# Smaller groups of rows between dot and add in the background PEER, and its rows shared out anew

## The diff under test

- Gelu and weighting go per 2 rows, and a row is added 2 rows behind its dot (`LAG`), no longer 4. The ring of 8 buffers and the rule for fetching stay.
- GpSimd copies 16 indices at once, in the middle of the 16 rows before, and not 4 just ahead of their rows.
- In the route stage of group 1 the scores of tile 0 are made first, head by head, kept on the chip, and VectorE ranks them there; the background then opens with the 5 parts that remain.
- The sums of pairs are made for two heads at a time, behind those heads' keys.
- `shares` is set anew: in group 2 project 60 to 68, local 27 to 23, prompt 47 to 34, mix 19 to 18, route 28 to 27; in group 3 project 67 to 74, local 31 to 27, prompt 54 to 38, sum 88 to 95. The limits stay at 224 and 608 rows in all.
- The first 4 rows after the fronts are fetched from indices already staged, before the wait for the last route stage.

```diff
 GATE_W = 256
 ROWS = 4
 UNITS = PH * TOPK // ROWS
+DOUBLES = 2 * UNITS
+LAG = 2
 NEW = NSEQ * NQ
...
 
         @block.tensor
         def _(pe):
+            def first_scores(u):
+
+                if u == 0:
+                    pe.wait_ge(keys_loaded, 16)
+                pe.wait_ge(query_kept, per_unit * (u + 1))
+                if u >= 4:
+                    pe.wait_ge(bg.peer.first_scored, u - 3)
+                for i in range(2):
+                    c = u % 4 * 512 + i * NK
+                    last = pe.matmul(score_ps[:, c:c + NK], queries[:, 2 * u + i, 0:P], keysT[:, 2 * u + i, :],
+                                     start=True, stop=True)
+                last.then_inc(first_ready, 1)
+
             for j, (u, b, c) in enumerate(jobs):
                 c0, n = chunks[c]
...
                 for half in range(2):
-                    if n:
+                    if n == 1 and ranking:
+                        pe.wait_ge(bg.peer.first_scored, 2 * half + 6)
+                    elif n:
                         pe.wait_ge(score_kept, 2 * n + half - 1)
                     for hp in range(half * PH, (half + 1) * PH):
                         last = pe.matmul(score_ps[:, hp * NK:(hp + 1) * NK], queries[:, hp, n * P:(n + 1) * P],
...
+            def first_keep(u):
+
+                act.wait_ge(first_ready, u + 1)
+                act.activation(ranked[:, 2 * u:2 * u + 2, :],
+                               score_ps[:, u % 4 * 512:u % 4 * 512 + 2 * NK].rearrange("p (a n) -> p a n", a=2),
+                               ACT.Copy).then_inc(bg.peer.first_scored, 1)
+
...
+            if ranking:
+                first_keep(7)
+                bg.open(act)
+                done = 1
+            for n in range(done, tiles):
                 s_stored.wait_free(act, n % 2)
                 for half in range(2):
...
+                bg.rank(v)
 
 
 def attend_sample(nc, block, sem, dr, bg, side):
...
             best = [peer.best[:, h, p, lo:lo + 8] for p in range(2)]
             besti = [peer.besti[:, h, p, lo:lo + 8] for p in range(2)]
             self.wait_round_before()
-            if h == 0 and lo == 0:
-                v.wait_ge(peer.score_loaded, 16 * self.tile + 16)
+            if isinstance(self.tile, int) and self.tile == 0:
+                if lo == 0:
+                    v.wait_ge(peer.first_scored, h + 1)
+                    apart(v, peer.dr["unwaited"])
+            elif h == 0 and lo == 0:
+                v.wait_ge(peer.score_loaded, 16 * self.tile)
                 apart(v, peer.dr["unwaited"])
             v.max(best[0], score[0])
             self.end_round(v.max(best[1], score[1]))
...
+    def pairs(self, h0):
+
+        v, peer = self.v, self.peer
+        heads, wide = slice(h0, h0 + 2), [P, 2, TOPK, TOPK]
         self.wait_round_before()
-        self.end_round(self.v.tensor_tensor(
-            peer.cand, peer.best[:, :, 0, :].unsqueeze(3).to_broadcast(wide),
-            peer.best[:, :, 1, :].unsqueeze(2).to_broadcast(wide), op=ALU.add))
+        self.end_round(v.tensor_tensor(
+            peer.cand[:, heads], peer.best[:, heads, 0, :].unsqueeze(3).to_broadcast(wide),
+            peer.best[:, heads, 1, :].unsqueeze(2).to_broadcast(wide), op=ALU.add))
         yield
-
-    def pairs(self, h0):
...
 
-PARTS = [("keys", h) for h in range(PH)] + [("sums",)] + [("pairs", h) for h in range(0, PH, 2)] + \
+PARTS = [part for h in range(0, PH, 2) for part in (("keys", h), ("keys", h + 1), ("pairs", h))] + \
     [("lookup", 0), ("lookup", 1), ("experts",), ("share",), ("total",)]
 LATE = 3 * UNITS // 4
-ROUNDS = {("sums",): 1, ("lookup", 0): 5, ("lookup", 1): 3, ("experts",): 1}
-ROUNDS.update({part: 5 for part in PARTS if part[0] in ("keys", "pairs")})
+ROUNDS = {("lookup", 0): 5, ("lookup", 1): 3, ("experts",): 1}
+ROUNDS.update({part: 5 for part in PARTS if part[0] == "keys"})
+ROUNDS.update({part: 6 for part in PARTS if part[0] == "pairs"})
+
+RANKED = sum(part[0] in ("keys", "pairs") for part in PARTS)
 
 
 def spread(first):
...
-        def fetch(pool, m, k, slot):
-
-            b = slot % 2 * ROWS + k
-            pool.wait_ge(self.added, ROWS * m + ROWS + k + 1)
+        copies = self.TKN // self.HALF + 1
+
+        def stage(pool, half, place):
+
+            pool.tensor_copy(self.staged[place][:], self.index[:, bass.ds(half * self.HALF, self.HALF)])\
+                .then_inc(self.staging, 1)
+
+        def half_rows(pool, n, i, place):
+
+            half = 2 * i + place
+            pool.wait_ge(self.staging, copies * n + half + 1)
             apart(pool, dr["unwaited"])
-            pool.indirect_dma_start(
-                out=self.row[b][:], out_offset=None, in_=dr["peer_uv"],
-                in_offset=bass.IndirectOffsetOnAxis(ap=self.staged[slot][:, k:k + 1], axis=0)
-            ).then_inc(self.row_loaded[b], 16)
-
-        def units(pool, n, i):
-
-            for s in range(self.BLOCK):
-                m = n * UNITS + i * self.BLOCK + s
-
-
-                pool.tensor_copy(self.staged[s][:], self.index[:, bass.ds((i * self.BLOCK + s) * ROWS, ROWS)])\
-                    .then_inc(self.staging, 1)
-                pool.wait_ge(self.staging, m + 1)
-                for k in range(ROWS):
-                    fetch(pool, m, k, s)
+            for at in range(self.HALF):
+                b = at % (2 * ROWS)
+                pool.wait_ge(self.added, self.TKN * n + self.HALF * half + at + ROWS + 1)
+                apart(pool, dr["unwaited"])
+                if at == 2 * ROWS:
+                    stage(pool, half + 1, 1 - place)
+                pool.indirect_dma_start(
+                    out=self.row[b][:], out_offset=None, in_=dr["peer_uv"],
+                    in_offset=bass.IndirectOffsetOnAxis(ap=self.staged[place][:, at:at + 1], axis=0)
+                ).then_inc(self.row_loaded[b], 16)
+
+        def both_halves(pool, n, i):
+            for place in range(2):
+                half_rows(pool, n, i, place)
 
...
 
-    def scalar_unit(self, act, n, j, before, following):
-
-        m = n * UNITS + j
-        act.wait_ge(self.dotted, ROWS * m + 3 * ROWS)
-        c = slice(ROWS * j, ROWS * (j + 1))
+    def scalar_pair(self, act, n, q):
+
+        act.wait_ge(self.dotted, ROWS * UNITS * n + 2 * q + 2 + 2 * ROWS)
+        c = slice(2 * q, 2 * q + 2)
         act.activation(self.coef[:, c], self.hid[:, c], ACT.Gelu_apprx_tanh).then_inc(self.gelued, 1)
-        if j == 0 and before:
+
+    def scalar_row(self, act, n, row, before, following):
+
+        worked = False
+        if row % 2:
+            self.scalar_pair(act, n, row // 2)
+            worked = True
+        if row == LAG - 1 and before:
             self.finish_tile(act, n - 1)
             self.store_tile(act, n - 1, n)
-        if j == 2 and before:
+            worked = True
+        if row == 3 * ROWS - 1 and before:
             act.wait_ge(self.y_stored, 16 * n)
             act.sem_inc(self.out_free, 1)
-        if following and ("share",) in following.get(j, []):
+        if row % ROWS == ROWS - 1 and following and ("share",) in following.get(row // ROWS, []):
             self.exp_shares(act, n + 1)
-        if j == UNITS - 1 and following:
+        if row == UNITS * ROWS - 1 and following:
             self.load_x1(act, n + 1)
+        return worked
 
     def finish_tile(self, act, n):
         self.dve.wait(act, n, "var")
...
 
+    def weigh_pair(self, v, n, q):
+        v.wait_ge(self.gelued, DOUBLES * n + q + 1)
+        c = slice(2 * q, 2 * q + 2)
+        v.tensor_tensor(self.coef[:, c], self.coef[:, c], self.share[:, c], op=ALU.mult).then_inc(self.weighted, 1)
+
     def weigh(self, v, n, j):
-        v.wait_ge(self.gelued, UNITS * n + j + 1)
+        v.wait_ge(self.gelued, DOUBLES * n + 2 * j + 2)
         c = slice(ROWS * j, ROWS * (j + 1))
-        v.tensor_tensor(self.coef[:, c], self.coef[:, c], self.share[:, c], op=ALU.mult).then_inc(self.weighted, 1)
+        v.tensor_tensor(self.coef[:, c], self.coef[:, c], self.share[:, c], op=ALU.mult).then_inc(self.weighted, 2)
 
     def add(self, v, n, j, k):
         b = j % 2 * ROWS + k
         if j == 0 and k == 0:
             v.wait_ge(self.y_set, n + 1 if self.units_of(n) == UNITS else n + 2)
-        if k == 0:
-            v.wait_ge(self.weighted, UNITS * n + j + 2)
+        if k % 2 == 0:
+            v.wait_ge(self.weighted, DOUBLES * n + 2 * j + k // 2 + 2)
         v.wait_ge(self.added, ROWS * UNITS * n + ROWS * (j + 3) + k)
         col = ROWS * j + k
         v.scalar_tensor_tensor(out=self.y[:], in0=self.row[b][:, D:2 * D], scalar=self.coef[:, col:col + 1], in1=self.y[:],
...
+    def add_behind(self, v, n, row):
+
+        pn, prow = (n, row - LAG) if row >= LAG else (n - 1, UNITS * ROWS + row - LAG)
+        if prow % 2 == 0:
+            self.weigh_pair(v, pn, prow // 2)
+        self.add(v, pn, prow // ROWS, prow % ROWS)
+
     def vector_step(self, v, n, j, k, before, following):
 
```

(153 more changed lines are left out.)

## What the kernel has to compute

```python
def block(xb):                                   # PEER, 128 tokens
    q = einsum('td,de->te', xb, wq).reshape(128, 8, 2, 128)
    s = einsum('thpc,hpnc->thpn', q, subkeys)
    s1, i1 = top_k(s[:, :, 0], 16)
    s2, i2 = top_k(s[:, :, 1], 16)
    cand = s1[..., :, None] + s2[..., None, :]   # 16 x 16 sums of each head
    cidx = i1[..., :, None] * 128 + i2[..., None, :]
    top, sel = top_k(cand, 16)
    idx = take_along_axis(cidx, sel)             # (cand, cidx: last two axes flattened)
    g = softmax(top)
    hid = einsum('thkd,td->thk', u_tab[idx], xb)
    act = g * gelu(hid)
    return einsum('thk,thkd->td', act, v_tab[idx])
```

## The kernel as it stood

| what | value |
|---|---|
| median of 3 runs | 4620.91 us |
| profiled execution, its own time | 4610.23 us |
| its span in the trace | 4608.5 us |
| granted TensorE clock, mean | 0.845 |
| busy: PE, DVE, ACT, POOL | 3316.7, 2964.2, 967.6, 1403.3 us |
| front of group 1 / groups 2 and 3 / rows after the fronts, by the trace | about 0-500 / 500-3325 / 3325-4608 us |
| DMA | 1579.67 MB, mean 343 GB/s |
| gathered rows, queue q0 | 1151.42 MB |

### Its profile

One profiled execution on the slowest core, in us unless ns is written; L12 is line 12 of the kernel. 1 busy time (PEld: TensorE's weight loads), 2 busy tenths in 40 slices (PEclk: granted clock), 3 DMA queues, 4 the chain that ended last, 5 costly groups with the idle time before them and its releaser, 6 DMA issues. The chain is left out here.

```text
span 4608.5 us, 38091 instructions
## 1 busy us (share of the span) xinstructions
PE 3316.7 (72%) x10704; PEld 1751.4 (38%) x10704; DVE 2964.2 (64%) x5704; ACT 967.6 (21%) x1941; POOL 1403.3 (30%) x1280
## 2 busy tenths in 40 slices
PE   8779886457968896555454549977767777778776
PEld 7467653344535343343111113433423333333332
DVE  0112278996876878997555557878586766756754
ACT  1110111342211011344232222211111111111111
POOL 0000023332332234332222223333244444444542
PEclk9889997668989997677667669988979999989988
DMA  5344489888998999778999998999889999999987
GB/s 205 127 145 188 156 323 391 299 307 328 399 391 348 355 369 390 282 260 303 391 407 410 404 375 332 360 393 351 320 349 420 421 421 420 421 421 421 421 357 327
DMA packets 312714, 1579.67 MB, mean 343 GB/s; under 512 B 36727, under 2 KB 96299, under 8 KB 156014
## 3 DMA queue, kind: packets, MB, share of 16 engines
q0 software_dynamic: 158288, 1151.42, 62.4%
q1 hardware_dynamic: 123710, 377.41, 21.5%
q10 hardware_dynamic: 30560, 49.03, 2.9%
HBM read 1526.49 MB, written 50.99 MB: 342 GB/s over the span
## 5 line engine op out<-in xcount | busy, mean ns | idle before, releaser
L1717 POOL DMA_INDIRECT peer_row<-in_peer_uv,peer_staged x608 | 764.7, 1258 | 1814.9 <-DVE peer_y L1924 1738.0
L1908 DVE SCALAR_TENSOR_TENSOR peer_row<-peer_row,peer_x 128x1024 f32<-128x1024 f32 x608 | 740.9, 1219 | 184.7 <-DMA peer_row<-in_peer_uv,peer_staged 159.6
L1924 DVE SCALAR_TENSOR_TENSOR peer_y<-peer_row,peer_coef,peer_y 128x1024 f32<-128x1024 f32 x608 | 777.5, 1279 | 0.0
L2088 PE MATMUL tail_y<-peer_row,tail_diag 128*128 128x512 f32 x960 | 477.0, 655 | 202.4 <-ACT tail_diag L2101 202.4
L2088 PE MATMUL tail_y<-tail_row,tail_diag 128*128 128x512 f32 x960 | 468.5, 647 | 129.7 <-ACT tail_diag L2101 129.7
L279 PE MATMUL pr_b<-pr_xT,pr_w 128*128 128x256 f32 (+2 forms) x1152 | 384.4, 497 | 62.6 <-DMA pr_w<-in_w_in 36.9
L891 PE MATMUL gs_gp<-gs_xT,gs_w 128*128 128x256 f32 (+2 forms) x1152 | 395.1, 497 | 43.5 <-DMA gs_w<-in_w_gate 21.5
L2088 PEld LDWEIGHTS tail_y<-peer_row,tail_diag 128*128 128x128 f32 x960 | 195.8, 209 | 482.8 <-issue 272.6
L2049 POOL DMA_INDIRECT peer_row<-in_peer_uv,tail_staged x240 | 272.7, 1136 | 327.7 <-PE tail_y L2088 253.5
L2049 POOL DMA_INDIRECT tail_row<-in_peer_uv,tail_staged x240 | 278.5, 1160 | 293.8 <-PE tail_y L2088 245.2
L2088 PEld LDWEIGHTS tail_y<-tail_row,tail_diag 128*128 128x128 f32 x960 | 193.9, 206 | 403.5 <-issue 231.6
(11 more groups left out here) (214 smaller groups left out, 4075.9 us busy)
## 6 DMA issues: line engine op xcount, KB each, us to landing
sa_kc<-in_cache_k SPq DMA_DIRECT2D x128, 512.0 KB, 13.4
sa_vc<-in_cache_v SPq DMA_DIRECT2D x128, 512.0 KB
pr_w<-in_w_in SPq DMA_DIRECT2D x27, 2048.0 KB, 10.9
gs_w<-in_w_gate SPq DMA_DIRECT2D x36, 1024.0 KB, 9.1
rt_w<-in_w_q SPq DMA_DIRECT2D x24, 1024.0 KB, 8.8
gs_w<-in_w_br SPq DMA_DIRECT2D x24, 512.0 KB, 6.2
gs_w<-in_w_br SPq DMA_DIRECT2D x12, 1024.0 KB, 8.6
mx_w<-in_w_out SPq DMA_DIRECT2D x12, 1024.0 KB, 11.1
```

Source lines behind the costliest of these rows:

```text
L1717: pool.indirect_dma_start(out=self.row[b][:], out_offset=None, in_=dr["peer_uv"], in_offset=bass.IndirectOffsetOnAxis(ap=self.staged[slot] ...
L1908: v.scalar_tensor_tensor(out=self.row[b][:, 0:D], in0=self.row[b][:, 0:D], scalar=1.0, in1=self.x1[:], op0=ALU.mult, op1=ALU.mult, accum_o ...
L1924: v.scalar_tensor_tensor(out=self.y[:], in0=self.row[b][:, D:2 * D], scalar=self.coef[:, col:col + 1], in1=self.y[:], op0=ALU.mult, op1=AL ...
L2088: done = pe.matmul(part[:], diag[r % (2 * ROWS)][:], row[place(j, k)][:, D + hf * 512:D + (hf + 1) * 512], start=j == start and k == 0, st ...
```

## Expected

The prediction took VectorE to bound the local and prompt stages and transfers the rows after the fronts. Its terms, 92 - 7 - 10 = 75 us saved, gave 4545 us, range 4495 to 4595.

## On the chip

Change in run time: -1.2%.

The kernel after took 4566.57 us (median, 4559.17 to 4574.77); the kernel before, run beside it, 4619.85 us. The ratio is 0.9883, 95% interval 0.9863 to 0.9904: 53 us or 1.2% faster. The profiled executions have spans of 4608.5 and 4557.4 us.

What follows compares the result with a forecast made beforehand.

Steps and rivals of the forecast that it cites:

- the prompt and local stages get shorter: Local and prompt stages of groups 2 and 3: 37 rows fewer at 2.50 us of VectorE, 92 us, nearly all on the path.
- the price of the rows in the stages that took them in: Group 2's project: 8 more steps, no cost counted; group 3's project, sum and route: about 20 rows more, 10 us.
- the earlier fetch counts nothing: Buffers fetched two rows earlier shorten the idle before the dots (152.9 us for gathers and x1); nothing counted.
- early ranking as mere room: Group 2's project: 13 opening parts moved to the first route, where VectorE is idle, against 8 more steps; no gain counted.
- The way to the other side: Late Gelus double the weighting's idle (122.4 us) and, with transfers slowed in project, give about 4670 us; chance of slower 0.09.
- The weighting's 7 us: Weighting runs twice as often, 152 more of 0.157 us, a third in stages VectorE limits: some 7 us come back.
- The sum of 75 us: Whole kernel: 92 us from the rows taken out, less 7 for weighting and 10 for group 3's added rows.

## Afterwards

### Why the time lay in the range and the reasons were only half right

**The main cause.** Most of the 53 us come from the row transfers: they begin earlier in the second group's project stage and run fuller from there on. Two parts of the change do this. With tile 0 ranked in the first route stage, the first gather goes out at 559.6 us and not at 612.3; with the ranking put back into project the kernel took 4605.24 us against 4566.57, 39 us more, and that stage alone was 42 us longer. From the first gather to its end the stage lasts 223 us, and 212 with the ranking put back, at 420 and 419 GB/s with full queues: the transfers set its end, and a later first gather moves it. With the add 2 rows behind the dot a buffer comes free two rows sooner; with the lag of 4 put back the kernel took 4597.85 us, 31 us more. With the lag of 2 kept, but each fetch held back by two rows, it took 4611.68 us. So it is the earlier fetch that pays and not the order of the adds.

Each part with the other undone gains 28 us (ranking) and 21 us (lag) on the kernel before, timed beside it at 4626.23 us; together that is about the whole. Both of these kernels still hold the rest of the change. Of that, the first four rows after the fronts, fetched early, may be worth some 6 us: the rows after the fronts took 1280 us before and 1274 after, and 1273 to 1275 in every kernel that keeps this part. Gelu by 2 rows and the copies of 16 indices were not tried alone. The mean granted TensorE clock is no rival: the kernel after with the rows as before ran at 0.842 to 0.849 and took 4567.62 us, the kernel before beside it at 0.840 to 0.850.

**How the wait looks.** Windows of 40 us over the second group's project stage, before and then after:

```profile
540.00:580.00 40.00, 39.08 (x115) 22.88 (x116) 30.81 (x151) 4.71 (x8) 0.00 (x0) 0.93 0.40 147
580.00:620.00 40.00, 35.87 (x111) 20.60 (x109) 26.97 (x59) 2.97 (x6) 6.63 (x10) 1.00 0.51 192
620.00:660.00 40.00, 33.52 (x97) 19.43 (x98) 28.52 (x66) 5.95 (x12) 12.15 (x12) 0.91 1.01 416
660.00:700.00 40.00, 37.76 (x103) 19.30 (x103) 27.92 (x51) 3.14 (x8) 16.01 (x14) 1.00 1.01 410
```

```profile
540.00:580.00 40.00, 38.87 (x111) 22.70 (x112) 19.35 (x24) 7.16 (x10) 9.58 (x11) 0.91 0.67 264
580.00:620.00 40.00, 35.81 (x104) 20.68 (x103) 35.92 (x78) 3.49 (x12) 17.23 (x13) 0.91 1.02 425
620.00:660.00 40.00, 32.68 (x94) 17.94 (x93) 32.64 (x66) 3.49 (x12) 15.27 (x12) 0.96 1.01 423
660.00:700.00 40.00, 34.72 (x96) 18.62 (x95) 34.74 (x72) 3.50 (x12) 17.56 (x13) 0.96 1.02 427
```

The last two numbers are the DMA share and the rate. Before, the queues stand at 0.40 and 0.51 while VectorE ranks, and no row can be gathered until it has. After, they are full from 580 us on, at 423 to 427 GB/s and not 410 to 416. The Trainium skill, in "DMA: Bandwidth & Descriptors", section "Measured (HBM→SBUF, 128 partitions, SWDGE, issued from GpSimd)", gives 425 GB/s for one core with transfers of 16 MB, and 341 with 1 MB. The trace comes to the first figure with gathers of 1 MB, several under way at once: 427 GB/s at most in these windows.

**Right: the prompt and local stages get shorter.** The prediction took 37 rows of 2.50 us (a dot and an add) out of them, 92 us. With the rows alone moved in the kernel before, these stages got 94 us shorter, so this term was right. From before to after they gave 38 + 38 = 76 us, and 83 us when the kernel after is set against itself with the old rows (681 us there, 598 after).

**Wrong: that this is the gain.** The kernel after with every stage's rows put back as they were took 4567.62 us, the time of after; the kernel before with the new rows took 4622.34 us beside 4626.23, no difference that can be told. The step that failed is the price of the rows in the stages that took them in. For the second group's project the prediction counted VectorE's steps (8 more, with 13 opening parts of tile 0 moved to a stage where VectorE is idle) and put nothing; but these are 21 rows more to transfer. For the third group it saw a DMA share of 0.94 in project, found that the rows would fit in VectorE but hardly in the queues, and put 10 us. Against the same kernel with the old rows they cost 42 us in project of the second group, 25 in project and 23 in the sum of the third: 90 us and not 10. In the first of these the queues are full at 422 GB/s, so a row of 1.05 MB costs by estimate 1.05 MB / 422 GB/s = 2.5 us there, as much as its dot and add cost in the prompt stage: the move exchanges one full resource for another. For 21 rows the estimate gives 52 us, for 42 measured. That VectorE, by ScalarE's waits for the dots, ended the project stage was a rival reason, and it fell: with most columns of the adds of the first 60 rows left out VectorE was busy 52 us less and the stage kept its 242 us. In the third group 7 rows more in each of the two stages cost 25 and 23 us, over 3 us a row; what ends these stages was not isolated.

**Wrong: that the earlier fetch counts nothing.** The prediction left it out because most of the idle before the dots lay where TensorE or the transfers set the end. But this idle is a sign of transfers that are not issued soon enough: with the longer lag 200 us of the second group's project ran at 407 GB/s, with the shorter at 422, and the sum of the third group took 359 us and not 338. With the shorter lag and the fetches held back it took 366 us. The Trainium skill's rule in "DMA: Bandwidth & Descriptors", section "Rules for kernel authors", is to issue a DMA early and wait for it late, so that its fixed setup cost overlaps; the runs agree that the early issue pays, and show it in the rate, 422 and not 407 GB/s.

**Wrong: early ranking as mere room.** The prediction used it to argue that the project stage could hold more rows. Its worth does not hang on the new rows: with the old rows, the early ranking and the shorter lag that stage is 200 us, before it was 229. With the new rows the ranking put back into it made it 42 us longer.

**The way to the other side.** It was to be waits for the Gelu that double. VectorE's waits for it rose from 90.0 to 136.0 us in all and did not decide: with the longer lag they fell to 6.5 us, and the kernel was slower. The weighting's 7 us cannot be told apart in these runs. The sum of 75 us against 53 measured therefore holds two large misses that nearly cancel: some 80 us too little for the rows where they went, and nothing for the earlier ranking and fetch, which bring most of the gain. That the range, 50 us to either side, held the time was luck.

### What to carry to other kernels

Before moving work from a stage that one engine limits, price it in the stage that takes it in, by that stage's own full resource: here a DMA share of 0.94 was no room, though VectorE had 60 us idle. Where gathers feed a ring of buffers, free each buffer as soon as possible and start the first gather as soon as possible, since here a first gather 54 us later made a stage 42 us longer. Put a shared-out table back alone before it is credited with a gain.

### What was not expected of the hardware

The transfers hold a level: in the second group's project 422 GB/s over 200 us whether VectorE is busy 169 or 117 of them, and 407 with a lag that leaves 4 buffers and not 6 between a row's fetch and its dot. The DMA share reads 1.02 and 1.01 there, so it does not tell the two rates apart: a full share is not yet the highest rate. The Trainium skill, in "DMA: Bandwidth & Descriptors", section "Where 436 GB/s comes from", says that for HBM to SBUF the HBM side binds at about 358 GB/s for a core, its half of what one HBM stack gives to two cores. Here, with one core running, the measured level is 422, and the measurement decides.
